# Later state clears, an earlier weight piece and a new order of calls in a fused hybrid layer on eight cores

### Which function is being tuned?

```python
h = rms_norm(x, norm_g)
u_lru, q_gla, k_gla, v_gla, g_lr, q_xa, gate = split(h @ w_in)
y_lru = rg_lru(causal_depthwise_conv(u_lru, conv_w, conv_b))  # 1024 wide, 8 heads
y_gla = gla(q_gla, k_gla, v_gla, g_lr, ...)                    # 4 heads, chunks of 64, 512 wide
y_xa = memory_cross_attention(q_xa, rms_norm(mem), w_mem_kv)   # 4 heads, 256 tokens, 512 wide
y = concatenate([y_lru, y_gla, y_xa]) * silu(gate)             # 2048 wide
out = rms_norm(x + y @ w_out, final_norm_g)
```

### Which lines change?

GpSimd's clears of its state (`ht`, `HST`, `QZ`, `SA`, `SBF`, `DEC`) move into `init()`, called after two statistics and transfers. `NEGH`, which the first statistic reads, has a semaphore of its own. `w1l(0)` is now the first transfer of GpSimd's queue; before it were the load of the constants, one statistic and the load of `WGL`. On SyncE one block of x rows (`lxa(0, 0)`) stays in front, the second goes behind the identity, the decay weights and the two memory loads. VectorE turns the identity into bf16 and makes `WGH` before anything else. TensorE does its six `gb` first and the transposes after. Nearly all other calls of all five lists stand in another order, the loop's too; the calls themselves are the same.

```diff
# GpSimd
+            def init():
+                for i in range(2):
+                    e.memset(HT[i][:, :, 0:HALO], 0.0)
+                e.memset(HST[:, :], 0.0)
+                e.memset(QZ[:, :, :], 0.0)
+                e.memset(SA[1][:, :, :], 0.0)
+                e.memset(SBF[0][:, :, :], 0.0)
+                e.memset(DEC[1][:, :, :], 1.0).then_inc(p_init, 1)
+                e.wait_ge(p_init, 1)
             e.memset(ONF[:, :], 1.0).then_inc(p_onf, 1)
-            e.memset(NEGH[:, :], -0.5)
...
-            e.memset(DEC[1][:, :, :], 1.0).then_inc(p_init, 1)
-            e.wait_ge(p_init, 1)
+            e.memset(NEGH[:, :], -0.5).then_inc(p_negh, 1)
+            e.wait_ge(p_negh, 1)
+            w1l(0)
+            wgll()
+            rs0(0)
+            wail()
+            init()
+            rs0(1)
+            w1l(1)
             cstl()
-            rs0(0)
-            wgll()
-            w1l(0)
-            rs0(1)
-            wail()
             w1l(7)
-            w1l(1)
+            cast(0, 0)
             rsa(1)
+            cast(0, 1)
             w1l(2)
# TensorE
             gb(0)
             gb(1)
-            tr(0, 0)
             gb(2)
             gb(3)
+            gb(4)
+            gb(5)
+            tr(0, 0)
             tr(0, 1)
-            gb(4)
+            u(0, 0)
             glr(0)
-            gb(5)
             u(0, 1)
-            u(0, 0)
-            lo(0)
             u(0, 2)
             lg(0, 0)
             u(0, 3)
             lg(0, 1)
+            tr(1, 0)
+            u(0, 4)
+            lo(0)
+            u(0, 5)
# VectorE
+            idn()
+            wgh()
             gbc(0)
+            msq(0)
             gbc(1)
+            gbc(2)
             xn(0, 0)
+            dcon()
+            gbc(3)
+            sqa(1, 0)
             xn(0, 1)
-            idn()
-            dcon()
-            msq(0)
-            gbc(2)
+            gbc(4)
             hte(0, 1)
-            gbc(3)
-            wgh()
-            sqa(1, 0)
+            gbc(5)
+            sqa(1, 1)
+            taps(0, 0, 1)
             glx(0)
-            sqa(1, 1)
-            gbc(4)
# SyncE
             lxa(0, 0)
+            ldi()
+            ldwg()
+            mxl(1)
+            mxl(0)
             lxa(0, 1)
-            ldi()
-            mxl(0)
             lxa(1, 0)
             lxa(1, 1)
-            ldwg()
-            mxl(1)
             w2gl(0)
```

More of the change, by code:

```diff
@@ L516, in pe_program @@
+            u(1, 0)
+            u(1, 1)
             lg(0, 6)
-            v(0, 0)
[L518 to L523, removed]
-            u(1, 2)
[L525 to L530, removed]
+            mtr(0)
+            xq(0, 0)
+            glr(1)
+            xq(0, 1)
+            v(0, 1)
+            g(1, 0)
+            v(0, 0)
@@ L531, in pe_program @@
+            ktr(0)
+            mtr(1)
+            g(1, 1)
+            lg(0, 7)
+            lg(1, 0)
+            u(1, 2)
+            kv(0)
+            lo(1)
             att(0, 0)
[L532 to L535, removed]
+            u(1, 3)
+            mk(0)
+            lg(1, 1)
+            mk(1)
             mv(0)
-            mk(0)
-            mk(1)
-            lg(1, 1)
+            v(1, 0)
+            sc(0, 0, 0)
+            sc(0, 0, 1)
             mv(1)
-            sc(0, 0, 0)
@@ L560, in pe_program @@
-            xq(1, 1)
             u(1, 4)
             u(1, 5)
+            xq(1, 1)
+            g(0, 7)
+            k(1)
+            lg(1, 3)
             pvm(0, 0)
-            lg(1, 3)
+            lg(1, 4)
+            att(0, 1)
+            q(1)
+            g(0, 2)
+            sc(1, 0, 0)
+            g(0, 3)
             o(0, 1)
+            lg(1, 5)
+            u(1, 6)
+            ptr(0, 1)
             v(1, 1)
-            u(1, 6)
+            u(1, 7)
+            g(1, 4)
             ones(0, 1)
-            u(1, 7)
@@ L570, in pe_program @@
[L570 to L573, removed]
+            sc(1, 0, 1)
+            pvm(0, 1)
+            outa(0, 0, 1)
+            outa(0, 1, 0)
+            outa(0, 1, 1)
             outa(0, 0, 0)
-            outa(0, 0, 1)
-            lg(1, 5)
             outb(0, 0, 0)
             outb(0, 0, 1)
-            pvm(0, 1)
+            outb(0, 1, 0)
+            outb(0, 1, 1)
+            g(1, 2)
+            g(1, 6)
             for t in range(T0, NT - 1):
-                outa(t - 2, 1, 0)
@@ L599, in pe_program @@
+                g(t - 1, 7)
+                kv(t - 1)
+                att(t - 1, 1)
+                g(t - 1, 3)
+                glr(t)
+                sc(t - 1, 1, 0)
+                lg(t - 1, 7)
+                g(t - 1, 5)
                 sc(t - 1, 1, 1)
@@ L633, in pe_program @@
                 sc(t, 0, 0)
[L634 to L638, removed]
+                outa(t - 1, 1, 0)
+                g(t, 2)
+                pvm(t - 1, 1)
+                g(t, 4)
+                outa(t - 1, 1, 1)
+                sc(t, 0, 1)
+                outb(t - 1, 1, 0)
+                outb(t - 1, 1, 1)
+                g(t, 6)
+            lg(14, 6)
+            att(14, 0)
+            kv(14)
+            glr(15)
             g(14, 5)
-            kv(14)
             g(14, 7)
-            g(14, 2)
-            att(14, 0)
-            lg(14, 6)
+            g(14, 3)
             lg(14, 7)
[L646 to L649, removed]
+            att(14, 1)
+            sc(14, 1, 0)
             u(15, 0)
-            sc(14, 1, 0)
             u(15, 1)
+            xq(15, 0)
             sc(14, 1, 1)
+            u(15, 2)
             lo(15)
-            xq(15, 0)
             o(14, 0)
@@ L897, in act_program @@
             hte(0, 0)
+            tap0(0, 0)
             glrc(0)
-            tap0(0, 0)
-            enx(0)
             tap0(0, 1)
+            th(0, 0)
             tap0(0, 2)
-            lnx(0)
-            th(0, 0)
             th(0, 1)
+            hte(1, 0)
             tap0(0, 3)
+            tap0(0, 4)
+            tap0(0, 5)
+            th(0, 2)
             ea(0, 0)
             em(0, 0)
-            th(0, 2)
-            tap0(0, 4)
             th(0, 3)
-            tap0(0, 5)
+            el(0, 0)
+            ex(0, 0)
+            tap0(0, 6)
+            enx(0)
+            lnx(0)
             ea(0, 1)
-            el(0, 0)
             em(0, 1)
[L916 to L922, removed]
             th(0, 4)
@@ L925, in act_program @@
             th(0, 5)
+            tap0(0, 7)
+            silu(0, 0)
+            tap0(1, 0)
+            th(0, 6)
+            tap0(1, 1)
+            el(0, 1)
+            xc(0, 0)
+            ex(0, 1)
             ea(0, 2)
-            th(0, 6)
             eqk(0)
[L929 to L932, removed]
+            xc(0, 1)
+            glrc(1)
             em(0, 2)
             el(0, 2)
-            ex(0, 2)
[L936 to L944, removed]
+            mte(0)
+            silu(1, 0)
+            th(0, 7)
+            silu(1, 1)
+            tap0(1, 2)
+            th(1, 0)
+            tap0(1, 3)
+            mke(1)
+            mke(0)
+            th(1, 1)
+            ea(0, 3)
+            ea(1, 0)
+            ex(0, 2)
             em(0, 3)
             enx(1)
-            th(1, 1)
-            mke(1)
-            ea(1, 0)
+            pe_(0, 0, 0)
+            lnx(1)
             el(0, 3)
[L951 to L955, removed]
+            pe_(0, 0, 1)
             gsq(0, 0)
             gln(0, 0)
-            el(1, 0)
-            pe_(0, 0, 1)
+            ex(0, 3)
             gex(0, 0)
+            eqk(1)
             silu(0, 4)
+            xc(1, 0)
+            silu(0, 5)
             silu(0, 6)
-            silu(0, 5)
-            silu(0, 7)
-            ex(1, 0)
             th(1, 2)
-            pe_(0, 1, 0)
-            xc(1, 0)
-            eqk(1)
             pe_(0, 1, 1)
-            sqa(2, 0)
-            silu(0, 2)
-            silu(0, 3)
             tap0(1, 4)
@@ L976, in act_program @@
             tap0(1, 5)
+            pe_(0, 1, 0)
+            sqa(2, 0)
+            th(1, 3)
+            th(1, 4)
+            silu(0, 7)
+            em(1, 0)
+            silu(0, 2)
+            silu(0, 3)
             gsq(0, 1)
-            th(1, 3)
-            sqa(2, 1)
             tap0(1, 6)
+            th(1, 5)
             ea(1, 1)
+            el(1, 0)
+            pe_(1, 0, 0)
             tap0(1, 7)
             em(1, 1)
-            th(1, 4)
+            ex(1, 0)
+            sqa(2, 1)
             gln(0, 1)
-            el(1, 1)
[L987 to L990, removed]
-            for t in range(T0, NT - 1):
[L992 to L997, removed]
+            gex(0, 1)
+            silu(1, 4)
+            ea(1, 2)
+            sqo(0, 0)
+            em(1, 2)
+            pe_(1, 0, 1)
+            el(1, 1)
+            ex(1, 1)
+            el(1, 2)
+            ex(1, 2)
+            silu(1, 2)
+            th(1, 6)
+            silu(1, 6)
+            sqo(0, 1)
+            for t in range(T0, NT - 1):
```

(167 more changed lines are left out.)

557 lines of the change are left out of this document (241 added, 316 removed).

### What did one profiled run look like?

The page is one execution under the profiler, slowest core; times in us unless marked ns, Lnnn a source line. Parts: engine busy times, 40 slices in busy tenths (PEclk is TensorE's granted clock), DMA queues, the critical chain, the costliest instruction groups (busy, mean ns, idle before and its releaser), DMA issues.

```text
span 904.9 us, 24602 instructions; the slowest of 8 cores (899.9 to 904.9 us)
## 1 busy us (share of the span) xinstructions
PE 863.8 (95%) x7056; PEld 624.9 (69%) x7136; DVE 705.5 (78%) x1399; ACT 776.0 (86%) x1562; POOL 401.6 (44%) x833
## 2 busy tenths in 40 slices
PE   4689999999999999999999999999999999999996
PEld 1366757777686777768686777867777786768773
DVE  3666777878788787978878797888878788887884
ACT  2387979989898989989898998989899898898993
POOL 3152335444353535435353634535353453534463
PEclk9889999999999999999999999999999999999999
DMA  7999974243313224242323324231432423143123
GB/s 170 184 157 178 206 135 107 71 124 72 97 42 109 72 71 124 71 118 47 92 63 79 115 72 123 58 100 40 106 89 72 124 71 89 38 99 72 36 58 136
DMA packets 92597, 87.95 MB, mean 97 GB/s; under 512 B 71473, under 2 KB 71985, under 8 KB 92465
## 3 DMA queue, kind: packets, MB, share of 16 engines
q1 hardware_dynamic: 84496, 70.86, 29.4%
q0 software_dynamic: 7824, 15.47, 11.3%
q10 hardware_dynamic: 146, 0.05, 0.0%
HBM read 67.88 MB, written 16.78 MB: 94 GB/s over the span
## 4 chain that ended last, share of the span: by engine, by line
PE 82%; ACT 5%; issue 4%; DMA 4%; DVE 3%; POOL 1%; DVEq 0%; ACTq 0%; POOLq 0%; SPq 0%; another core or an unknown queue 0%
PE pb L274 33%; PE pb L428 11%; PE pb L259 11%; PE pb L442 10%; PE pb L290 5%; PE pb L268 2%; PE pb L417 2%; DMA W<-w 2%; PE pb L403 1%; PE pb L269 1%; DMA NX<-wg 1%; PE pb L332 1%; PE pb L386 1%; PE pb L341 1%; ACT P L876 1%
## 5 line engine op out<-in xcount | busy, mean ns | idle before, releaser
L274 PE MATMUL pb<-ht,W 128*128 128x256 bf16 x3072 | 356.6, 273 | 0.0
L274 PEld LDWEIGHTS pb<-ht,W 128*128 128x128 bf16 x3072 | 297.9, 98 | 41.0
L1230 DVE SCALAR_TENSOR_TENSOR LU<-pb,PV,LU 128x256 f32<-128x256 f32 x384 | 172.1, 478 | 28.7 <-ACT LU L765 13.5
L1728 POOL TENSOR_TENSOR LM<-LM,IU 128x256 f32<-128x256 f32 x128 | 103.9, 813 | 98.1 <-ACT LM L799 63.9
L259 PE MATMUL pb<-ht,W 128*128 128x259 bf16 x1024 | 134.9, 284 | 4.4 <-DVE MGB L1405 2.5
L1720 POOL CAST UB<-LU 128x256 bf16<-128x256 f32 x128 | 53.2, 416 | 178.5 <-DVE LU L1230 178.5
L1252 DVE TENSOR_TENSOR_SCAN LM<-LA,HST,LM 128x256 f32<-128x256 f32 x128 | 97.6, 763 | 34.9 <-POOL LM L1728 34.9
L428 PE MATMUL pb<-W,sgl 128*128 128x512 bf16 x508 | 119.9, 379 | 1.9 <-POOL sgl L1737 0.5
L259 PEld LDWEIGHTS pb<-ht,W 128*128 128x128 bf16 x1024 | 101.4, 101 | 27.5 <-issue 11.1
L442 PE MATMUL pb<-W,sgx 128*128 128x512 bf16 x483 | 114.7, 379 | 3.0 <-DMA W<-w 1.4
L1737 POOL TENSOR_TENSOR sgl<-sgl,LM 128x256 bf16<-128x256 bf16 x128 | 88.2, 689 | 0.9 <-ACT sgl L808 0.9
(11 more groups left out here) (142 smaller groups left out, 1452.8 us busy)
## 6 DMA issues: line engine op xcount, KB each, us to landing
xl<-x SPq DMA_DIRECT2D x64, 512.0 KB, 4.1
out<-xl SPq DMA_DIRECT2D x31, 512.0 KB, 3.1
W<-w POOLq DMA_DIRECT2D x12, 1024.0 KB, 20.0
WKV<-wkv POOLq DMA_DIRECT2D x2, 1024.0 KB, 19.6
W2G<-w SPq DMA_DIRECT2D x2, 1024.0 KB, 14.0
MX<-mem SPq DMA_DIRECT2D x2, 512.0 KB, 12.3
WAI<-wai POOLq DMA_DIRECT2D x1, 512.0 KB, 15.9
out<-xl SPq DMA_DIRECT2D x2, 256.0 KB, 2.2
```

Of the source, the lines that this page charges most:

```text
L274: m = e.matmul(out=PB[b][:, off + i * T:off + (i + 1) * T], lhsT=W1[:, piece, dc, (c0 + i) * 128:(c0 + i + 1) * 128], rhs=HT[t % 2][:, dc, ...
L1230: m = e.scalar_tensor_tensor(out=LU[:, n % 4, :], in0=PB[b][:, kk:kk + T], scalar=pv(PV_CONVW + 4 * c + kk), in1=LU[:, n % 4, :], op0=ALU. ...
L1728: e.tensor_tensor(out=LM[:, np_ % NLM, n % 2, :], in0=LM[:, np_ % NLM, n % 2, :], in1=IU[:, np_ % NLA, n % 2, :], op=ALU.mult).then_inc(p_ ...
```

### How fast was the old version?

| what | value |
|---|---|
| time, median of 3 | 906.51 us |
| the profiled execution: its time, its span | 906.44 us, 904.9 us |
| PE busy | 863.8 us, 95% of the span |
| ACT busy | 776.0 us, 86% |
| DVE busy | 705.5 us, 78% |
| POOL busy | 401.6 us, 44% |

### What happened to the run time?

New time over old: 0.9968, so close to no change.

The kernel after takes 903.57 us (median of 6, 903.34 to 904.57) and the kernel before, timed beside it, 906.84 us (median of 6). The ratio is 0.9968 with an interval of 0.9955 to 0.9982, so the change makes the kernel faster by about 3 us, 0.3%. On another chip the same pair measured 903.78 and 906.56 us, a ratio of 0.9973 (0.9963 to 0.9983).

A forecast was written before the change was run, and what follows sets the result against it. TensorE was taken to bound the steady loop, leaving the start to gain: 2 us plus 7.6 us, near 9.6 us, less 3 us taken back, so 906.5 - 6.6 = 899.9 us. Predicted 900 us, range 893 to 906 us.

The forecast's parts named there:

- The side: Whole kernel: faster by over 0.3% at chance 0.75, within 0.3% at 0.15, slower by over 0.3% at 0.10.
- The loop: Steady part: TensorE busy 50.72 of 51 us, some 4 us idle over the whole loop, little of it expected back.
- 7.6 us for two waits: Start: TensorE's waits for VectorE's gain copies, 2.51 us at the second projection and 5.12 us at the first gate matmul, go.
- the first projection: Start: with the first weight piece issued about 10 us sooner, it runs at some 24 us, 2 us sooner.
- what is taken back later: From 30 us on, DMA engines are full (share 1.08), so later weight pieces take back part of the lead, 3 us.
- a statistic that the forecast named without a price: Start: a memory statistic ahead of the first normalised rows, so that the transposes come no sooner; no size given.

### Why was the prediction half right?

The forecast was a gain of 6.6 us, to 899.9 us; the kernel went from 906.84 to 903.57 us, 3.3 us less. The side is right and the time lies in the range, but the gain is half of the forecast. The loop was judged rightly: TensorE is busy 50.99 us of 51 there, and loop and end together cost 0.5 us, mean of the cores. In the sum, one term was near (7.6 us for two waits), one had the wrong sign (the first projection) and one was near in size for the wrong reason (what is taken back later).

**The main cause.** Before the change TensorE stood in the start for VectorE, whose list had two copies of the norm gains out of their PSUM banks late: 2.51 us at 30.53 us and 5.12 us at 40.12 us, 8.1 us on the mean of the cores. The change puts these copies early, and no such wait is left. From the first projection to the first gate matmul TensorE's lag (start time less the work already done) grew by 25.20 - 13.92 = 11.3 us before and by 19.38 - 15.02 = 4.4 us after, 6.9 us less. The forecast had 7.6 for this term. With the two copies alone moved in the kernel before it grew by 5.9 us, 5.4 less, and the kernel took 902.97 us against 905.02, a ratio of 0.9981 (0.997 to 0.9991), 1.7 us. The whole change has 2.4 and 2.9 us by its two ratios. It was timed on other chips, where the kernel before is 1.5 to 1.8 us slower, so the share that the copies have of it is more than half by these numbers but not well known. With the copies alone the next projection then waited 4.62 us for its weight piece, and the change issues that piece one place sooner.

**First step that failed: the first projection at some 24 us, 2 us sooner.** It started at 25.99 us on the slowest core (before: 26.11), and on the mean of the cores it was 0.9 us later in time and 1.1 us in lag. The issue of the first weight piece did move, from 11.80 to 1.92 us, but the piece was not what TensorE stood for: before the change it was busy with transposes, gain matmuls and the low-rank product of the gates from 15.94 us up to the first projection. After the change it stood 4.24 us, until 24.04 us, for the second block of normalised rows. Two things made that block late. SyncE loads it behind the memory rows now, and the early weight piece shares the DMA engines with it, whose share from 12 to 18 us rose from 0.70 to 1.01: ScalarE could square it at 17.90 us, in place of 10.24 before. And VectorE has the statistic of tile 1's first block ahead of it, which waited for its x rows until 21.46 us, so the second block was normalised at 22.61 us. The wait of 5.41 us for the memory rows until 14.80 us, a statistic that the forecast named without a price, delayed the first block (17.15 us) and was over before the other two arrived. With the weight piece put back behind the first statistic and nothing else changed, the memory rows were read at 11.72 us, the second block of x was squared at 13.41 us, the normalised rows came at 14.07 and 17.22 us, and the first projection started at 22.59 us, then behind the piece itself. With GpSimd's new start alone in the kernel before, the ratio was 0.9994 (0.9984 to 1.0005), no gain. The Trainium skill, "DMA: Bandwidth & Descriptors", section "Issuing engines are not separate DMA queues", says that transfers of all issuing engines run on the same 16 DMA engines and interleave. The two readings of the memory rows, which SyncE loads, agree: 14.80 us with a piece of GpSimd's queue ahead of them and 11.72 us without.

**Second step that failed: the later weight pieces take back a part of the lead, put at 3 us.** Something took back 3.9 us before tile 2 and 0.5 us in the loop and the end, near the size, but it was not the weights: TensorE waited 0.5 us for weight pieces on the mean of the cores, and 0.6 us before the change. From 85 us to tile 2 its waits are 3.8 us in all on that mean (before: 1.1). The largest is for a bank that VectorE frees with the sum of the decay, behind ScalarE's exponential and logarithm: 2.14 us at 90.56 us, 1.7 us on the mean. Then come 0.62 us for ScalarE's squares, 0.6 us for transposed probabilities that VectorE copies, and on four cores of eight the half clock, which costs 0.9 us on the mean of all (the length of the stretch, times what its mean granted clock lacks to 1.00). These stretches of the slowest core of the kernel after (us, busy PE, granted clock, DMA share, GB/s) show the clock:

```profile
88.00:90.00 2.00, 0.42 (x4) 1.00 1.10 162
90.00:92.00 2.00, 0.84 (x14) 0.89 1.05 164
92.00:94.00 2.00, 1.98 (x9) 0.50 1.13 164
94.00:96.00 2.00, 2.00 (x16) 0.76 1.02 166
96.00:98.00 2.00, 2.00 (x20) 1.00 1.14 186
```

TensorE was busy 0.42 us from 88 to 90 us and 0.84 us from 90 to 92, then the granted clock was 0.50, 1.2 in place of 2.4 GHz. The Trainium skill, "TensorE: Matmul & The Clock Gate", section "HAM oscillation — how this bites in real kernels", tells of waits for DMA between bursts of matmuls that bring the lower clock back inside a kernel. These rows agree that a wait between bursts does it, and here the wait was for a PSUM bank.

Three kernels tell what this loss is. With the new start and the old order from 84 us on, TensorE waited 3.75 us at the same place and the lag grew by 6.9 us from there to tile 2 (new order: 6.2), so the new order behind 84 us is not at fault. With the sum of the decay moved earlier the wait became one of 3.24 us for ScalarE's squares, and the lag grew by 7.1 us. With one projection put into the gap, 0.8 us of the 3.9 stayed, and the ratio was 0.9966 (0.9953 to 0.9978), not to be told from that of the change. So after the new start ScalarE and VectorE are behind TensorE at 85 us: the sum of the decay ended 4.0 us sooner than before (89.5 us on the mean of the cores, against 93.5), where TensorE was 6.4 us ahead. Whether that is their pace in any order, or comes of the new order of their calls ahead of 84 us, is not shown. In the kernel before, and with the two copies alone moved, the same stretch cost 2.3 and 2.0 us of lag, but TensorE came to it with 6.4 and 3.8 us more lag.

**What bounds a larger gain.** With the first weight piece put back, TensorE's first projection was 3.3 us ahead of the change on the mean, and the waits for weight pieces rose to 5.0 us, 3.4 to 7.2 us by core. The mean span of the cores fell by 3.1 us against before on the same chip (the change, on another: 2.4), but the ratio of the times was 0.998 (0.9966 to 0.9993). With that and the projection moved together, on the chip of the second timing of the change, the waits were 6.3 us and the ratio 0.9967 (0.9954 to 0.998), against 0.9973 for the change. So the 3 us that the sum of the forecast lacks do not come from one place: an earlier TensorE meets the weights, at its first projection (21 to 25 us) and at 42 to 49 us, and then ScalarE and VectorE near 90 us. Left open is how much each of the two would give if both were cured; no kernel here was free of both.

### What carries over to other kernels?

Before pricing an earlier transfer, look at what ended the consumer's wait: here TensorE was busy up to the start of its first projection, and a weight piece ten microseconds sooner only delayed the rows that it did need. Follow the last wait back from the consumer; a longer wait elsewhere on the way (5.41 us for the memory rows) may be over before it counts. An in-order engine that holds a PSUM bank with a late copy is the cheaper find: two lines moved gave 1.7 us, where a change of several hundred gave 2.4 to 2.9. Set times and leads against a kernel before that ran on the same chip: here it differed by 1.8 us from chip to chip. In a start-up where everything is filled at once, carry a lead forward to the first point where another engine or the weights set the pace, take the difference there, and look at the slowest core, not the mean.

### What did the runs show that I had not expected?

- The granted clock of the rows is not what TensorE's durations say in the first 30 us. In the kernel after eight matmuls of the same shape took 1.89 us with a granted clock of 1.00 and with 0.50, and 1.05 us later:

```profile
25.99 1.89 PE L259 MATMUL pb<-ht,W 128*128 128x259 bf16 x8 [0.94 <-DVE ht L1167]
...
38.55 1.89 PE L259 MATMUL pb<-ht,W 128*128 128x259 bf16 x8 [0.74 <-DVE LU L1230]
...
47.65 1.05 PE L259 MATMUL pb<-ht,W 128*128 128x259 bf16 x8 [1.32 <-DVE LU L1230]
```

```profile
26.00:28.00 2.00, 2.00 (x12) 1.00 1.10 172
...
38.00:40.00 2.00, 1.45 (x7) 0.50 1.08 155
...
46.00:48.00 2.00, 0.68 (x7) 1.00 1.07 155
```

  The first level read from the column would be wrong; the duration of a known group tells it.
- The same wait doesn't bring the half clock on every core. With the new start and the old order behind it TensorE waited 3.75 to 3.86 us near 89 us on all eight cores. The granted clock then fell to 0.50 on seven, and stayed at 1.00 on the eighth, after 3.76 us of waiting; in the kernel after, waits of 1.54 to 2.16 us brought it on four cores, and waits of 1.04 to 1.72 us did not on the other four.
- A lead on the mean of the cores need not reach the time in full. With the first piece put back the mean span fell by 3.1 us against before on the same chip, and the slowest core of an execution by 1.9 us; for the kernel after, on another chip, these were 2.4 and 2.5 us.
- Small transfers pay for a large one ahead of them: `WGL`, 64 KB, landed 4.5 us after its issue before, and 18.9 us after it in the kernel after, right behind the first weight piece.
